# Expert norm, router and transposes moved into the cross-attention's output projection; the first expert turn peeled, the last turn's scatter split

## The edit

In the output projection, ScalarE now multiplies each finished row with the gain of the expert norm (`y`), and one step later TensorE multiplies it with the router into PSUM bank 4 and transposes it into banks 5 to 7; ScalarE copies the transposes into token order after every four rows. GpSimd squares the rows and adds them up. The factor of the norm, one number per token, is applied afterwards: to the router's result, and to the tokens in token order. The buffers for the first expert groups are placed over data of the attention, and the loads of groups 0 and 1 (four halves) are issued inside the attention; group 2 is issued when the mixture begins. The gather of the first turn is done in quarters between its expert products. In the last turn the rows are scattered, added, squared and summed after `d1`, `d2` and `d3` instead of behind it; the down weights are laid out so that each half of a group serves one 512-wide product. The final norm multiplies with the gain on GpSimd for 12 rows. The unneeded zeroing of `y_h`, `y_l`, `putT` and the turn's scatter of nothing are left out.

```diff
 stage_cross
+            sp.wait_ge(q.sem, q.at("o4"))
+            for n, u in ((0, 0), (0, 1), (1, 1)):
+                load_half(sp, A, env, n, 0, u)
             sp.wait_ge(caches["kv_out"], 32)
+            sp.wait_ge(q.sem, q.at("o8"))
+            load_half(sp, A, env, 1, 0, 0)
...
+            for k in range(KD - 1):                                   # gpsimd
+                pool.wait_ge(v.sem, v.at(f"w{k}"))
...
+                nc.gpsimd.tensor_tensor(square[:, :], res[:, k, :], res[:, k, :], ALU.mult).then_inc(squared, 1)
+                pool.wait_ge(squared, 2 * k)
+                nc.gpsimd.tensor_tensor(acc[:, 0:T], acc[:, 0:T], square[:, :], ALU.add).then_inc(squared, 1)
...
+            def by_token(j):                                          # tensor
+                pe.wait_ge(a.sem, a.at(f"y{j}"))
+                for c, n in enumerate(ROWS):
+                    mm(ps[0:n, 4, 36 * c:36 * c + 36], y[:, j % AHEAD_ROWS, c * P:c * P + n], wr[:, j, :], start=(j == c == 0), stop=False)
+                if j % 4 == 0 and j:
+                    pe.wait_ge(a.sem, a.at(f"z{j // 4 - 1}"))
+                for c, n in enumerate(ROWS):
+                    ins = nc.tensor.transpose(ps[0:n, 5 + c, (j % 4) * P:(j % 4 + 1) * P], y[:, j % AHEAD_ROWS, c * P:c * P + n], ident)
+                q.done(ins, f"x{j}")
...
                 q.done(ins, f"w{j}")
+                if j:
+                    by_token(j - 1)
...
-            for n in (2, 3):                                          # scalar
-                split(n)
+            for j in range(KD - 1):
+                if j in (3, 7):
+                    split(2 + j // 4)
+                act.wait_ge(v.sem, v.at(f"w{j}"))
+                if j >= AHEAD_ROWS:
+                    act.wait_ge(q.sem, q.at(f"x{j - AHEAD_ROWS}"))
+                a.done(fn(y[:, j % AHEAD_ROWS, :], res[:, j, :], ACT.Copy, scale=par("g_moe", j)), f"y{j}")
+                if j in (4, 8, 12):
+                    act.wait_ge(q.sem, q.at(f"x{j - 1}"))
+                    for c, n in enumerate(ROWS):
+                        ins = fn(x2t[0:n, c, (j // 4 - 1) * 512:(j // 4) * 512], ps[0:n, 5 + c, :], ACT.Copy)
+                    a.done(ins, f"z{j // 4 - 1}")

 stage_moe
-            nm.pe(pe, ps, K("ones"))                                  # tensor: 16 sums, then router and transposes
-            for c in range(C):
-                for k in range(KD):
-                    ins = mm(ps[0:rows[c], c, 0:36], xn[:, k, c * P:c * P + rows[c]], wr[:, k, :],
-                             start=(k == 0), stop=(k == KD - 1))
...
+            def first_turn():
+                pe.wait_ge(chosen, C)
+                pe.wait_ge(ar.sem, ar.at("scaled"))
+                qr.done(gather(0), "g0")
+                qr.done(gather(1), "g1")
+                pe.wait_ge(vr.sem, vr.at("take"))
+                turned()
+                pe.wait_ge(ar.sem, ar.at("g0"))
+                experts(0, 0)
+                q.left_out(pe, "s0", 0, KH)
+                qr.done(gather(2), "g2")
+                pe.wait_ge(ar.sem, ar.at("g1"))
+                experts(1, 0)
...
+            def last_of_all(i):
...
+                for n, rows in enumerate((None, range(8), range(8, 12), range(12, 16))):
+                    down(n, i)
+                    if rows is None:
+                        continue
+                    pe.wait_ge(y_low, n + 1)
+                    for k in rows:
+                        if k >= 3:
+                            pe.wait_ge(last, k - 2)
+                        mm(ps[:, k % 3, 0:T], y_h[:, k * P:(k + 1) * P], putT[:, :], start=True, stop=False)
+                        mm(ps[:, k % 3, 0:T], y_l[:, k * P:(k + 1) * P], putT[:, :], start=False, stop=True).then_inc(scattered, 1)
+                    for k in rows:
+                        pe.wait_ge(f_square, k + 1)
+                        mm(ps[:, 3, 0:T], ones, sq[:, k % 4, :], start=(k == 0), stop=(k == KD - 1)).then_inc(f_summed, 1)
...
+            ar.done(fn(y[:, j % AHEAD_ROWS, :], res[:, j, :], ACT.Copy, scale=par("g_moe", j)), "y")    # scalar, row 15
+            ar.done(fn(rstd[:, :], rstd[:, :], ACT.Sqrt), "root")
+            for c, n in enumerate(ROWS):
+                ins = fn(x2t[0:n, c, 1536:2048], ps[0:n, 5 + c, :], ACT.Copy, scale=rstd[0:n, c:c + 1])
+            ar.done(ins, "z")
+            for c, n in enumerate(ROWS):
+                ins = fn(x2t[0:n, c, 0:1536], x2t[0:n, c, 0:1536], ACT.Copy, scale=rstd[0:n, c:c + 1])
+            ar.done(ins, "scaled")
...
+            for k in range(12, KD):                                   # vector, final norm
+                stt(out=fin_row(k), in0=res[:, k, :], scalar=par("g_final", k), in1=inv[:, :], op0=ALU.mult, op1=ALU.mult
+                    ).then_inc(f_done, 1)
+            for n in range(0, 12, 4):
+                dve.wait_ge(scaled, n + 4)
+                tt(fin[0][:, n:n + 4, :], fin[0][:, n:n + 4, :], inv[:, :].unsqueeze(1).to_broadcast([P, 4, T]), ALU.mult
+                   ).then_inc(f_done, 1)
```

More of the change, by code:

```diff
@@ L2183, in stage_moe @@
[L2183 to L2189, removed]
@@ L2190, in stage_moe @@
-        router = (["zero"] + [f"r{c}" for c in range(C)] + ["gmax", "gdiff", "geq", "gidx", "gfirst", "gone", "pen", "le"]
+        slot_gate = sb("slot_gate", [P, 1])
+        y_h, y_l = (rounded(n, [P, D], "mrg", w) for n, w in (("y_h", 0), ("y_l", D)))
+        slot = env["expert_slots"]
+        stored, chosen, squared = sem("e_stored"), sem("e_chosen"), sem("e_squared")
+        y_low, scattered, last, f_square, f_summed, scaled = (
+            sem(f"e_{n}") for n in ("ylow", "scattered", "last", "fsq", "fsum", "fgain"))
@@ L2191, in stage_moe @@
+        f_mean, f_root, f_inv, f_done = (sem(f"e_{n}") for n in ("fmean", "froot", "finv", "fdone"))
+        qr = Steps(ctx, nc, "e_pe0", ["r", "x", "sum", "rank", "count"] + [f"g{g}" for g in range(4)])
+        ar = Steps(ctx, nc, "e_act0", ["y", "root", "z", "scaled", "ex", "e2"] + [f"g{g}" for g in range(4)])
+        router = (["zero", "var", "inv", "le0", "gmax", "gdiff", "geq", "gidx", "gfirst", "gone", "pen", "le"]
                   + sum([[f"top{n}", f"eq{n}", f"idx{n}", f"first{n}", f"one{n}"] + (["le2"] if n == 0 else []) for n in range(2)], [])
-                  + ["sel", "dv", "gsum", "pg", "e2p", "g1", "g1p", "g2", "c0", "comb"] + [f"rank{c}" for c in range(C)]
@@ L2226, in rest_of_turn, with first_of_next @@
                     group(n, i % QUADS)
-            end = last_turn(sp)
-            with sp.Fori(0, end) as i:
-                rest_of_turn(i)
+            def first_of_next(i):
                 for n, free in enumerate(("u3", "d1", "d3")):
@@ L2232, in _ @@
                     group(n, (i + 1) % QUADS)
+            rest_of_turn(0)
+            first_of_next(0)
+            end = last_turn(sp)
+            with sp.Fori(1, end) as i:
+                rest_of_turn(i)
+                first_of_next(i)
             rest_of_turn(end)
-            for n in range(0, KD, 4):
-                sp.wait_ge(nf.done, n + 4)
-                sp.dma_start(O["y"][:, n:n + 4, :], xn[:, n:n + 4, :]).then_inc(stored, 16)
+            for n, done in ((12, 4), (0, 5), (4, 6), (8, 7)):
+                sp.wait_ge(f_done, done)
+                src = fin[0][:, n:n + 4, :] if n < 12 else fin[1][:, :, :]
+                sp.dma_start(O["y"][:, n:n + 4, :], src).then_inc(stored, 16)
             sp.wait_ge(stored, 64)
@@ L2259, in _ @@
+            qr.done(ins, "x")
+            pe.wait_ge(squared, 2)
             earlier, ones = K("lt_le", b=P), K("ones")
             for c in range(C):
+                ins = mm(ps[:, 3, c:c + 1], acc[:, c * P:(c + 1) * P], ones[:, 0:1], start=True, stop=True)
+            qr.done(ins, "sum")
+            pe.wait_ge(vr.sem, vr.at("sel"))
+            for c in range(C):
                 for e in range(c + 1):
-                    left = (earlier if e == c else ones)[0:rows[e], 0:rows[c]]
-                    ins = mm(ps[0:rows[c], c, 0:NE], left, sel[0:rows[e], e, :], start=(e == 0), stop=(e == c))
@@ L2264, in _ @@
-                qr.done(ins, f"rank{c}")
+                    left = (earlier if e == c else ones)[0:ROWS[e], :]
+                    ins = mm(ps[:, 0, c * NE:(c + 1) * NE], left, sel[0:ROWS[e], e, :], start=(e == 0), stop=(e == c))
+            qr.done(ins, "rank")
             for e in range(C):
-                ins = mm(ps[:, 3, 0:NE], ones[0:rows[e], :], sel[0:rows[e], e, :], start=(e == 0), stop=(e == C - 1))
+                ins = mm(ps[:, 4, 0:NE], ones[0:ROWS[e], :], sel[0:ROWS[e], e, :], start=(e == 0), stop=(e == C - 1))
@@ new lines, in next_gather, with end_of_turn @@
+            def next_gather(g, i):
+                if g >= 2:
+                    pe.wait_ge(a.sem, a.at(f"x{g - 2}", i))
+                else:
+                    pe.wait_ge(v.sem, v.at(f"s{12 + g}", i))
+                q.done(gather(g), f"x{g}")
+            def end_of_turn(i):
```

(145 more changed lines are left out.)

290 lines of the change are left out of this document (138 added, 152 removed).

## The program it belongs to

```python
x = x + cross_attend(rmsnorm(x, g_xa), mem_k, mem_v, wq, wo)     # ends in: ... @ wo, 512 -> 2048
x = x + hmoe(rmsnorm(x, g_moe), ...)
x = rmsnorm(x, g_final)

def hmoe(xn, w_r1, b_r1, w_r2, b_r2, w_g, w_u, w_d):
    t = xn.reshape(B * L, D)
    lg = t @ w_r1 + b_r1                                   # 4 groups
    grp = argmax(lg);  p_grp = softmax(lg)[grp]
    le = (t @ w_r2 + b_r2)[the 8 experts of grp]           # 32 experts
    top_v, top_i = top_k(le, 2)
    gate = softmax(top_v) * p_grp
    comb = sum(one_hot(grp * 8 + top_i, 32) * gate)
    h = silu(einsum('td,edf->tef', t, w_g)) * einsum('td,edf->tef', t, w_u)     # hidden 256
    return einsum('tef,efd->td', h * comb, w_d)
```

## Where the time went without the edit

| What | Value |
|---|---|
| median of 3 runs | 2205.23 us (2195.24 to 2206.26) |
| profiled execution, its own time | 2202.04 us |
| its span in the profile | 2200.3 us |
| TensorE matmuls busy | 1947.2 us, 88% of the span |
| VectorE busy | 891.2 us, 41% |
| ScalarE busy | 547.0 us, 25% |
| GpSimd busy | 340.0 us, 15% |
| HBM read | 397.06 MB |
| mean over the span | 186 GB/s |
| 1730 to 1760 us: DMA engines' busy share, rate | 1.00, 427 GB/s |
| 1600 to 1640 us: the same | 0.00, 1 GB/s |

### Profiler output for the unedited kernel

One profiled execution on the slowest core, in us unless ns is written; L12 is line 12 of the kernel. 1 busy time (PEld: TensorE's weight loads), 2 busy tenths in 40 slices (PEclk: granted clock), 3 DMA queues, 4 the chain that ended last, 5 costly groups with the idle time before them and its releaser, 6 DMA issues. The chain is left out here.

```text
span 2200.3 us, 32451 instructions
## 1 busy us (share of the span) xinstructions
PE 1947.2 (88%) x12967; PEld 1576.4 (72%) x12967; DVE 891.2 (41%) x1515; ACT 547.0 (25%) x801; POOL 340.0 (15%) x307
## 2 busy tenths in 40 slices
PE   6999999997999999999999799999877877877765
PEld 6999999985777767767767699999776543434332
DVE  5543444455353343433543544556334212112113
ACT  3333232221112122121221433334323211111112
POOL 6630022121120211202102000362000000000000
PEclk9999999998999999999999999999977988888888
DMA  6444344422312213122221344645605799999994
GB/s 241 172 154 168 111 155 156 156 94 109 116 48 88 76 49 126 38 88 81 83 88 57 120 159 154 247 154 193 247 1 235 308 429 429 427 428 428 429 428 169
DMA packets 40404, 409.35 MB, mean 186 GB/s; under 512 B 5892, under 2 KB 7688, under 8 KB 11400
## 3 DMA queue, kind: packets, MB, share of 16 engines
q1 hardware_dynamic: 40328, 408.25, 47.2%
HBM read 397.06 MB, written 11.18 MB: 186 GB/s over the span
## 5 line engine op out<-in xcount | busy, mean ns | idle before, releaser
L1062 PE MATMUL ps<-xn,ring 128*128 128x288 f32 x1024 | 272.9, 417 | 26.6 <-ACTq L1248 16.2
L363 PE MATMUL ps<-x_high,w_high 128*128 128x288 f32 x928 | 263.4, 309 | 15.6 <-ACT w_high L522 15.6
L364 PE MATMUL ps<-x_rest,w_high 128*128 128x288 f32 x928 | 259.1, 304 | 0.0
L1062 PEld LDWEIGHTS ps<-xn,ring 128*128 128x128 f32 x1024 | 190.7, 192 | 94.2 <-ACTq L1248 16.5
L2301 PE MATMUL ps<-ring,xg 128*32 128x512 f32 x1024 | 153.0, 751 | 71.8 <-DMA ring<-in_w_egu 71.8
L363 PEld LDWEIGHTS ps<-x_high,w_high 128*128 128x128 f32 x928 | 182.8, 197 | 18.0 <-ACT w_high L522 16.1
L364 PEld LDWEIGHTS ps<-x_rest,w_high 128*128 128x128 f32 x928 | 182.2, 196 | 0.5
L2301 PEld LDWEIGHTS ps<-ring,xg 128*32 128x32 f32 x1024 | 39.2, 133 | 161.8 <-issue 120.2
L522 ACT ACTIVATE w_high<-w_raw 128x2048 fp32r<-128x2048 f32 x58 | 110.9, 1914 | 173.6 <-DMA w_raw<-in_w_main 87.5
L624 DVE TENSOR_TENSOR w_rest<-w_raw,w_high 128x2048 fp32r<-128x2048 f32 x58 | 139.5, 2407 | 23.5 <-ACT w_high L522 23.4
L368 PE MATMUL ps<-x_high,w_rest 128*128 128x288 f32 x928 | 134.0, 297 | 1.9 <-DVE w_rest L624 1.9
(11 more groups left out here) (527 smaller groups left out, 3571.2 us busy)
## 6 DMA issues: line engine op xcount, KB each, us to landing
ring<-in_w_egu SPq DMA_DIRECT2D x64, 2048.0 KB, 20.5
ring<-in_w_ed SPq DMA_DIRECT2D x32, 2048.0 KB, 20.5
w_raw<-in_w_main SPq DMA_DIRECT2D x58, 1024.0 KB, 4.9
ring<-in_w_gate SPq DMA_DIRECT2D x24, 2048.0 KB, 7.9
ring<-in_w_up SPq DMA_DIRECT2D x8, 2048.0 KB, 7.8
ring<-in_w_out SPq DMA_DIRECT2D x8, 2048.0 KB, 7.9
ring<-in_w_up_rw SPq DMA_DIRECT2D x8, 1024.0 KB, 7.0
cst<-in_c_in SPq DMA_DIRECT2D x4, 1024.0 KB, 8.7
```

Source lines behind the costliest of these rows:

```text
L363: mm(o, high[:, t % 2, k, :], x_h[:, k, :], start=(k == 0), stop=False)
L364: ins = mm(o, high[:, t % 2, k, :], x_l[:, k, :], start=False, stop=False)
L1062: ins = mm(ps[:, 0, 0:T], w[b][:, t, d * P:(d + 1) * P], xn[:, t, :], start=(t == 0), stop=(t == n - 1))
```

## Timing with the edit

The kernel now needs 1.3% less time.

| What | Before | After |
|---|---|---|
| median | 2204.68 us (4 runs) | 2173.45 us (4 runs) |
| lowest to highest | 2195.24 to 2206.26 us | 2169.36 to 2180.37 us |
| ratio, 95% interval | | 0.9873 [0.9845, 0.9901] |
| profiled execution, own time; span | 2202.04; 2200.3 us | 2169.36; 2167.6 us |
| TensorE matmuls busy | 1947.2 us | 1910.7 us |

The kernel is faster by 31 us by the medians; by the ratio's interval the gain is 22 to 34 us. The forecast was 39 us, and 39 us lie outside this interval.

The account below looks back on a forecast made before the run. The prediction took expert weights to bound the kernel where the change acts; 24 us earlier in front plus 15 us less tail gave 39 us of 2205, so 2167 us, 8 times in 10 within 2154 to 2183.

Parts of the forecast that it names:

- The weight stream bounds the stage: From the first freed buffer to the last landing: 45 groups stream in 444.7 us at 424 GB/s, bytes unmoved by the change.
- The front: Before the weight stream: the first expert group ends near 1695 us instead of 1718.9 us, 24 us earlier.
- The projection with the folded router: Output projection: router products and transposes cost 13 us, two waits 3.5 us each; it ends near 1672 instead of 1652 us.
- the norm: Behind the projection: GpSimd's last squares and the inverse root take 4 us.
- the selection: Behind the projection and the norm: selection of the experts takes 5.5 us.
- rank and places, 2.5 us: Between selection and gather: ranking the tokens and writing their places takes 2.5 us.
- two quarters of the gather, 6 us: Ahead of the first expert group's end: two quarters of the first turn's gather take 6 us.
- The tail, 15 us less: From the last weights' landing to the end: 22 us instead of 36.7 us, 15 us less.
- Only four of sixteen rows are scattered, squared and summed behind the last quarter: In the tail: only four rows' work remains behind the last quarter, whose product queues behind the previous quarter's sums; 22 us counted.
- The sum: Whole kernel: front 24 us and tail 15 us together save 39 us of 2205.

## Review

### Why the prediction was right in its direction and too large in its size

The main cause of the measured gain is that the expert weights start to stream again earlier: the first freed buffer is loaded 78.6 us after the projection's first product instead of 95.8 us, 17.2 us less. The shorter tail behind the last landing adds 6.3 us (30.4 for 36.7 us). Both are read from one trace of each kernel; in three traces of kernels with the changed kernel's code in this stretch it took 75.9 to 80.2 us, so the 17.2 us can be 15.6 to 19.9. With only the tail put back the kernel took 2179.93 us, 20.4 us under the kernel before beside it (17 to 24 by the interval) and 6.5 us above the changed one, which agrees with both parts.

**The weight stream bounds the stage, and the change doesn't touch it: right.** The prediction took 444.7 us for 45 groups. In the kernel before, the changed one and six variants the stretch from the first freed buffer's load to the last landing lies between 444.2 and 444.6 us. With two more quarters of the gather ahead of the first product, the first freed buffer came 6.3 us later and the stream made nothing of it good. From 1700 to 2100 us the changed kernel's row of the stretch shows 428 GB/s. The Trainium skill's page "DMA: Bandwidth & Descriptors", section "Measured (HBM→SBUF, 128 partitions, SWDGE, issued from GpSimd)", has 425 GB/s for 16 MB when the other core of the pair is idle; this trace, with halves of 2.1 MB that SyncE issues on one core, agrees.

**The front, from the projection's first product to the first freed buffer's load, 24 us: right in kind, 17.2 us in size.** The projection with the folded router was forecast to take 20 us more, of which 13 us for router and transposes and twice 3.5 us for rows that wait behind a weight split. It took 22.0 us more: a step rose from 1.6 to 2.6 us, some 15 us in 15 steps, TensorE stood idle twice for 2.7 us, and the rows behind these two waits show granted clocks of 0.50 and 0.58. With the add put ahead of the split, idle time fell from 5.4 to 3.1 us. Behind the projection, the norm took 5.0 us for 4, the selection 5.4 us for 5.5. The term that was most off is the next one, "rank and places, 2.5 us; two quarters of the gather, 6 us". They took 4.3 us and 8.5 us (the gather's own products), 4.3 us more of the 7 that the front fell short. TensorE had idled for 6.8 us during the selection, and the rows behind show a granted clock of 0.50, 1.2 instead of 2.4 GHz; the prediction had priced both at full clock. With matmuls of no use put into that idle time the clock stayed at 1.00, the rank products took 1.53 instead of 2.90 us and the two quarters 5.62 instead of 8.53 us. The Trainium skill's page "TensorE: Matmul & The Clock Gate", section "What's actually happening", says that the array's clock goes to 1.2 GHz when TensorE idles and back to 2.4 GHz under sustained work; the trace agrees.

**Where the 17.2 us come from.** Not from hiding the router, for TensorE was full in the projection (12.11 of 12.5 us busy). The fold takes 26.3 us away behind the projection and puts 22.0 us into it, 4.3 us net. In the kernel before, 15.0 us of that stretch passed from the last row's add to the first router product (1652.67 to 1667.72 us), with the squares, their sum, the factor and the scaling; the router took the other 16.2 us. In the changed kernel GpSimd, idle there before, squares the rows while TensorE works (some 21 of 51.3 us busy), and 5.0 us are left from the last add to the logits. So the norm's work went under the projection and the router's, with the transposes, came back at its own price, and more. With the router and the transposes taken out of the steps and done in one go behind the projection, the front was still 15.1 us shorter than before the change (80.7 us, against 75.9 to 80.2 us with the fold); the median was 2176.78 us, 3.3 us above the changed kernel, which the intervals of the ratios do not tell apart. The norm's own share is read from the stretches; no run put the norm back alone. Of the rest, 5.6 us lie between selection and places, where VectorE no longer waits 5.26 us for ScalarE's copies of the transposes and the gates, and 7.3 us between places and first freed buffer. Of these last, the gather in quarters gives 6.3 us, by the kernel that gathers whole.

**The tail, 15 us less: it gave 6.3.** "Only four of sixteen rows are scattered, squared and summed behind the last quarter": this step failed. The prediction counted 22 us from the last landing to the end, with a fourth product that waits for the sums of one quarter. But the queue of TensorE was behind already at the third. Its weights landed at 2132.3 us, and it started at 2140.74, behind the scatter and the sums of eight rows; the fourth started 10.7 us behind its landing. Twice more TensorE then stood for 1.6 us between product and scatter. So eight rows, not four, are still to be scattered when the last weights land (2137.24 us), and the sums of the squares have only just begun, at 2136.76 us. With the third and fourth product issued ahead of those sums the tail was 26.2 us, 4 us less. What stayed above the forecast's 22 us is not fully taken apart; in that kernel the last rows went at 0.75 us each, for one round trip from TensorE over VectorE and ScalarE per row.

**The sum.** Forecast 39 us; by the traces the change gives 23.7 us, and by the medians the kernel is 31 us faster. The two profiled spans differ by 8.9 us more, because the code ahead of the projection took that much less in the changed kernel's execution; such differences come from one execution to the next. Why the medians too lie 7.5 us further apart than the 23.7 us stays open. In two later sets the kernel before took 2200.33 and 2202.02 us, which would make it 27 to 29 us. The two errors of the sum, 7 us in front and 9 us behind, were in the same direction, so that the forecast came within 8 us of the medians' difference is in part luck.

### What to carry to other kernels

Work that is moved onto a full engine is not hidden: the projection with router and transposes took 22.0 us more. Work that goes to an idle engine beside it can be: 15.0 us of norm became 5.0. In front of a stream that runs without a gap, look for the first event that frees a buffer and shorten the chain to it; each microsecond there is one at the end. When a last stage is split to overlap with arriving data, write down the in-order queue of each engine against the landing times: a product that is ready must not stand behind sums that wait for other engines.

### What the runs showed of the hardware

- After the 6.8 us in which TensorE waited for the selection, its granted clock was 0.50 in the rows of the changed kernel from 1676 to 1686 us, with TensorE busy for nearly all of them, 0.92 in the next and 1.00 in the one after. With matmuls in the idle time it was 1.00 throughout.
- From the start to the projection, the changed kernel and its six variants, alike there, took 1614.4 to 1624.7 us in seven executions, and the projection with its router 49.5 to 53.9 us in five. Differences below some 10 us are better read from a stretch of the trace than from two spans; the stream, by contrast, repeats between 444.2 and 444.6 us in all eight.
